# Value chunks by half the rows, later modulations and a moved context load in a fused two-block transformer kernel

## The chip, the cores and the metric

The kernel runs on one core of a Trainium2 chip. The metric is the device time of one execution in microseconds (us). Runs of the kernel before gave 777.11, 778.62 and 779.36 us; the median is 778.62 us.

## The reference

The program computes two blocks over a sequence of 256 tokens with 1024 features, in 32-bit floats. The first block modulates a normalised x by shift, scale and gate vectors, which come from a condition vector through a large matrix. It projects the result to queries, keys and values of two attention branches of 8 heads each and to two gates. Branch a is softmax attention with a bias that depends on distance; branch b is a stick-breaking attention. The gated sum of both goes through an output matrix, and a feed-forward network with a short causal convolution follows:

```python
mod = silu(c) @ w_ada + b_ada                       # 6 vectors of 1024
h = rms_norm(x, g_mix) * (1 + sc_m) + sh_m
qa, ka, va, qb, kb, vb, gate_logits = split(h @ w_in)   # 6 x 512, 2048
g_a, g_b = split(sigmoid(gate_logits))
x = x + gt_m * ((g_a * (attn_a @ w_br_moba) + g_b * (attn_b @ w_br_sb)) @ w_out)
x = x + gt_f * ffn(rms_norm(x, g_ffn) * (1 + sc_f) + sh_f)
```

The second block has an even layer (a long convolution, a Fourier mix, gates) and an odd layer (a short convolution and window attention, with keys and values of a context beside its own). Each has its own modulation. In the even layer and for the odd layer's scale and shift there are two condition vectors, one for x and one for a context of 256 tokens, which runs through the even layer too.

## The kernel before, in words

**Weights.** All weights are cut into chunks of 128 partitions x 2048 numbers (1 MB). `stream_order` (line 69) writes the order of one single stream: 93 chunks of the projections ("lin"; the first two are loaded apart) and 48 chunks of the modulation matrices ("mod"). SyncE loads the stream in this order into four slots of `raw` (line 330); a load waits until the chunk four places earlier has been used. A lin chunk takes three steps: ScalarE casts it to `w_hi` (line 390), VectorE subtracts to get the rest `w_lo` (line 902), and TensorE multiplies it three times (line 1471: hi x hi, hi x lo, lo x hi), so that the product has nearly full 32-bit precision. Both `w_hi` and `w_lo` have three slots. A mod chunk is no work for TensorE: VectorE multiplies it with a condition vector and sums along the row (line 869, two instructions per vector), with `w_lo` of the next lin chunk as its scratch. Modulations below 24 and from 44 on have one vector; those from 24 to 43 have two and cost four such instructions. On VectorE the modulations that stand ahead of a lin chunk in the stream run just ahead of its subtraction (`split`, line 889).

**Stages.** The order is: head (8 modulations, norm of x, chunks 0 and 1 without splitting), the query stage (chunks 0 to 11, `LIN_QKV`), the gate stage (12 to 19, `LIN_GATE`), the branches (20 to 23), the output (24 to 27), the feed-forward network (28 to 60), the even layer (`LIN_EIN` on) and the odd layer (`LIN_OIN` on).

**Query stage.** Chunks 0 to 3 are queries and keys of branch a, 4 and 5 its values, 6 to 9 and 10, 11 the same of branch b. Each chunk holds 1024 rows by 256 columns. Queries and keys come out as features by tokens (`features`, line 1480). Values come out as tokens by features (`tokens`, line 1493): h is the stationary operand and the chunk the moving one, 256 columns wide. Chunks alternate between PSUM banks 0 and 1, and ScalarE copies each to `proj` (`take_out`, line 464). TensorE waits for the copy two chunks back, and ahead of the gate stage for all twelve (line 1660).

**Gate stage.** Eight gate chunks are interleaved with the attention of four head pairs. At an even chunk TensorE does the scores of branch a for the next pair, with a bias table of each head added by a matmul (`moba_scores`, line 1599; the bias at lines 1610 and 1611), then the exponents of branch b. At an odd chunk it transposes the softmax (line 1633), does values and the scores of branch b. VectorE does, at an even chunk, the row maxima (line 1005), one modulation, the normalising (lines 1011 and 1016), any further modulation and the subtraction; at an odd chunk the low part of the last pair's output (line 1022), one modulation, the softplus (line 1047), any further modulation and the subtraction. The bias tables lie in a scratch tensor in memory, `diff`, and ScalarE loads them head by head into three slots (`load_trev`, line 444): three in the query stage, the next as scores are done. ScalarE also loads the context (line 492), after its last query-stage copy; both kinds of load share its DMA queue. x is loaded by SyncE (line 339). `xs` holds x and the context side by side, per row tile 256 columns of each.

**Feed-forward, even and odd layer.** Per step c of the network a value-half and a gate-half chunk are multiplied, VectorE adds the convolution's taps (lines 1111 and 1116), and the product goes through a down chunk. Modulations stand ahead of some down chunks and of the first and the last gate-half chunk. In the odd layer window attention runs in eight pairs (`W_PAIRS`): scores (line 1970), exponentials on ScalarE (line 811), normalising, transposes, values, with one lin chunk in each; ScalarE casts the chunk of two later just ahead of the exponentials. Four modulations stand ahead of the odd layer's chunks 4 to 7.

Of the kernel before, what the change touches and what calls it, by code (L numbers as in the profile page):

```python
# [13 lines left out]
P = 128  # L14
# [111 lines left out]
def build(nc, xs_d, cond_d, vec_d, rel_d, w_d, fw_d, c0_d, c1_d, c2_d, c3_d, diff_d, out_d):  # L126
    ctx = ExitStack()
    with ctx:
# [17 lines left out]
        xs = sb("xs", [P, KT, 2 * T])  # L146
# [29 lines left out]
        h_first = xs[:, :, T:2 * T]  # L176
# [144 lines left out]
        def _(sp):  # L321
# [50 lines left out]
        def _(act):  # L372
# [31 lines left out]
            def square(name, k):  # L404

                s = NORMS[name][1]
                nc.scalar.activation(square_tmp(name)[:, k, :], xs[:, k, s * T:(s + 1) * T],  # L407
# [83 lines left out]

            act.dma_start(xs[:, :, T:2 * T], xs_d[:, :, T:2 * T]).then_inc(sem("ctx_loaded"), 16)
# [342 lines left out]
            for k in range(KT):  # L835
                act.wait_ge(sem("oout_evac"), k + 1)
                square("last", k)
                nc.scalar.activation(last_x[:, k, :], xs[:, k, 0:T], ACT.Copy,
# [5 lines left out]
        def _(dve):  # L844
# [79 lines left out]
            def norm(name, coefs_before, rstd_of=None, ks=range(KT), between=None):  # L924
# [6 lines left out]
                for i in range(len(ks) + 2):  # L931
                    if i == len(ks) and between:
                        between()
                    if i < len(ks):
                        k = ks[i]
                        nc.vector.scalar_tensor_tensor(norm_tmp[:, k, :], xs[:, k, s * T:(s + 1) * T],  # L936
# [19 lines left out]
            def first_scaled(p0, p1, done, count):  # L956
# [9 lines left out]
                for k in range(2 * p0, 2 * p1):  # L966
                    nc.vector.scalar_tensor_tensor(norm_tmp[:, k, :], xs[:, k, 0:T], coef[:, k:k + 1], rstd[:, 0:T],
# [112 lines left out]
            for i in range(4):  # L1080
# [10 lines left out]
                for t in range(2):  # L1091
# [6 lines left out]
                    nc.vector.scalar_tensor_tensor(xs[:, k, 0:T], src, shift_col(ADA_GT_M, k),  # L1098
                                                   xs[:, k, 0:T], ALU.mult, ALU.add).then_inc(sem("out_evac"), 1)
# [72 lines left out]
            for k in range(KT):  # L1172
                if k % 2 == 0:
                    if k < 6:
                        dve.wait_ge(sem("down_bank"), k // 2 + 1)
                    else:
                        dve.wait_ge(sem("lin_done"), LIN_OPEN + LIN_EIN)
                nc.vector.scalar_tensor_tensor(xs[:, k, 0:T], wide[:, k // 2, (k % 2) * T:(k % 2 + 1) * T],
                                               shift_col(ADA_GT_F, k), xs[:, k, 0:T], ALU.mult,
# [73 lines left out]
            for k in range(KT):  # L1253
                nc.vector.scalar_tensor_tensor(xs[:, k, 0:T], xs[:, k, 0:T], col("g_final", k), rstd_x,
# [43 lines left out]
            def eout_evac(i, t, s):  # L1298

                c, k = eout_k(i, t, s)  # L1300
                nc.vector.scalar_tensor_tensor(xs[:, k, c], wide[:, 2 * (i % 2) + t, c], shift_col(E_GT, k, s),  # L1301
                                               xs[:, k, c], ALU.mult, ALU.add).then_inc(sem("eout_evac"), 1)
# [133 lines left out]
            for i in range(4):  # L1436
                if i < 3:
                    dve.wait_ge(sem("lin_done"), LIN_OPEN + LIN_OOUT + i + 1)
                for t in range(2):
# [6 lines left out]
                    nc.vector.scalar_tensor_tensor(xs[:, k, 0:T], src, shift_col(O_GT, k),  # L1446
                                                   xs[:, k, 0:T], ALU.mult, ALU.add).then_inc(sem("oout_evac"), 1)
# [751 lines left out]
```

## Time and profile before

| | |
|---|---|
| median of three runs | 778.62 us |
| the profiled execution, its own time | 784.57 us |
| its span, first to last instruction | 782.8 us |
| TensorE busy (PE) | 760.3 us, 97% |
| VectorE busy (DVE) | 643.3 us, 82% |
| ScalarE busy (ACT) | 386.4 us, 49% |
| DMA moved | 154.94 MB, mean 198 GB/s |
| granted TensorE clock, mean | 0.986 of full speed |

Each row of the section on rows below is from that one execution; times are from the start of its span. PE is TensorE's matmuls, PEld its weight loads, DVE VectorE, ACT ScalarE; a q behind the name is the engine's sequencer, which issues DMAs. L1471 is line 1471 of the kernel. PEclk is the granted clock as a share of full speed. A matmul of 32-bit floats that is not split appears as two instructions. The busy time of matmuls is modelled, so starts are read rather than ends.

### The profile page before, as it was taken

The page shows a single profiled execution, that of the slowest core. Times are in us where ns is not written, and L with a number is a line of the kernel's source. Part 1 is how long each engine was busy: PE and PEld are TensorE (multiplying, and loading weights), DVE is VectorE, ACT ScalarE, POOL GpSimd, SP SyncE. Part 2 cuts the span into 40 slices and gives each one's busy share as a digit, 9 for nine tenths or more (in the row PEclk, how much of TensorE's full clock was granted, in tenths as well). Part 3 has the DMA queues.
Part 4 walks back from the last instruction along what each step waited for, and adds up shares of the span by engine and source line. Part 5 has one row for each costly group of instructions (what it writes and reads, how often), then busy time and mean ns, then how long its engine had stood idle before and what let it go on. Part 6 is the DMA issues. An engine that isn't in the chain of part 4 may idle for free.

```text
span 782.8 us, 13021 instructions
## 1 busy us (share of the span) xinstructions
PE 760.3 (97%) x5414; PEld 696.0 (89%) x5414; DVE 643.3 (82%) x1030; ACT 386.4 (49%) x530; POOL 1.3 (0%) x10
## 2 busy tenths in 40 slices
PE   8999997999999999999999999999999999899996
PEld 3699986999999999999999998888777899899995
DVE  5887784995897898999988769999989977976753
ACT  4544454557447545554537532321464355445752
POOL 0000000000000000000000000000000000000000
PEclk9899998999999999999999999999999999999998
DMA  9999995765563567656656251212105542854101
GB/s 356 418 392 385 359 384 208 254 228 194 190 254 128 208 224 264 260 221 238 248 214 216 81 187 56 97 66 107 55 0 214 213 149 95 321 179 144 58 2 54
DMA packets 25927, 154.94 MB, mean 198 GB/s; under 512 B 2660, under 2 KB 7309, under 8 KB 7821
## 3 DMA queue, kind: packets, MB, share of 16 engines
q1 hardware_dynamic: 22940, 150.37, 51.9%
q10 hardware_dynamic: 2930, 3.76, 1.5%
q8 instruction: 42, 0.69, 0.3%
q14 instruction: 15, 0.12, 0.0%
HBM read 153.06 MB, written 1.06 MB: 197 GB/s over the span
## 4 chain that ended last, share of the span: by engine, by line
PE 84%; DVE 7%; DMA 5%; ACT 2%; issue 1%; SPq 1%; DVEq 0%; ACTq 0%
PE psum L1471 70%; DMA consts<-diff 3%; DMA raw<-in_w 2%; DVE w_lo L902 2%; DVE w_lo L869 2%; PE psum L1506 1%; PE psum L1558 1%; PE psum L1806 1%; PE psum L1994 1%; PE psum L1970 1%; PE psum L1982 1%; PE psum L1792 1%; PE psum L1656 1%; DVE att L936 1%; PE psum L1641 1%
## 5 line engine op out<-in xcount | busy, mean ns | idle before, releaser
L1471 PE MATMUL psum<-h_hi,w_hi 128*128 128x256 f32 (+1 forms) x1296 | 392.1, 303 | 2.0 <-DVE arena L1116 0.8
L1471 PE MATMUL psum<-h_lo,w_hi 128*128 128x256 f32 (+1 forms) x1296 | 387.5, 299 | 0.0
L1471 PE MATMUL psum<-h_hi,w_lo 128*128 128x256 f32 (+1 forms) x1296 | 387.4, 299 | 0.0
L1471 PEld LDWEIGHTS psum<-h_hi,w_hi 128*128 128x128 f32 x1296 | 248.2, 192 | 12.9 <-issue 2.6
L1471 PEld LDWEIGHTS psum<-h_lo,w_hi 128*128 128x128 f32 x1296 | 248.4, 192 | 8.1 <-issue 0.5
L1471 PEld LDWEIGHTS psum<-h_hi,w_lo 128*128 128x128 f32 x1296 | 248.2, 192 | 7.5
L902 DVE TENSOR_TENSOR w_lo<-raw,w_hi 128x2048 fp32r<-128x2048 f32 x90 | 206.0, 2289 | 28.3 <-ACT w_hi L390 27.4
L390 ACT CAST w_hi<-raw 128x2048 fp32r<-128x2048 f32 x90 | 171.5, 1907 | 44.5 <-DMA raw<-in_w 39.8
L869 DVE SCALAR_TENSOR_TENSOR w_lo<-raw,cond 128x1024 fp32r<-128x1024 f32 x88 | 104.2, 1221 | 8.3 <-PE psum L1471 7.5
L869 DVE SCALAR_TENSOR_TENSOR w_lo<-raw,arena 128x1024 fp32r<-128x1024 f32 x48 | 56.8, 1220 | 8.7 <-ACT arena L440 6.9
L595 ACT ACTIVATE arena<-psum,vec 128x256 f32<-128x256 f32 x44 | 22.5, 566 | 58.6 <-DVE g_lo L1132 54.3
L1194 DVE SCALAR_TENSOR_TENSOR arena<-att,vec,arena 128x256 f32<-128x256 f32 x116 | 47.0, 480 | 0.1
L1471 PE MATMUL psum<-g_hi,w_hi 128*128 128x256 f32 x160 | 45.5, 285 | 0.0
L1471 PE MATMUL psum<-g_lo,w_hi 128*128 128x256 f32 x160 | 45.3, 283 | 0.0
L1471 PE MATMUL psum<-g_hi,w_lo 128*128 128x256 f32 x160 | 45.3, 283 | 0.0
L407 ACT ACTIVATE att<-xs 128x256 f32<-128x256 f32 x32 | 12.4, 412 | 44.3 <-DVE xs L1301 24.0
L1471 PEld LDWEIGHTS psum<-g_hi,w_hi 128*128 128x128 f32 x160 | 30.7, 192 | 0.1
L1471 PEld LDWEIGHTS psum<-g_lo,w_hi 128*128 128x128 f32 x160 | 30.7, 192 | 0.0
L1471 PEld LDWEIGHTS psum<-g_hi,w_lo 128*128 128x128 f32 x160 | 30.7, 192 | 0.0
L1111 DVE SCALAR_TENSOR_TENSOR arena<-psum,vec,arena 128x255 f32<-128x255 f32 x44 | 19.2, 477 | 10.7 <-ACT arena L595 10.7
L424 ACT ACTIVATE h_hi<-att,modv 128x256 fp32r<-128x256 f32 x48 | 22.6, 504 | 8.4 <-DVE att L936 8.4
L1194 DVE SCALAR_TENSOR_TENSOR att<-arena,att 128x256 f32<-128x256 f32 x56 | 22.5, 480 | 0.0
(234 smaller groups left out, 764.4 us busy)
## 6 DMA issues: line engine op xcount, KB each, us to landing
raw<-in_w SPq DMA_DIRECT2D x139, 1024.0 KB, 4.9
arena<-in_w SPq DMA_DIRECT2D x2, 1024.0 KB, 12.0
xs<-in_xs SPq DMA_DIRECT2D x1, 1024.0 KB, 10.0
consts<-diff ACTq DMA_DIRECT2D x8, 128.0 KB, 8.7
xs<-in_xs ACTq DMA_DIRECT2D x1, 1024.0 KB, 21.8
out<-xs SPq DMA_DIRECT2D x2, 384.0 KB, 2.8
consts<-in_c ACTq DMA_DIRECT2D x1, 512.0 KB, 3.5
arena<-in_c ACTq DMA_DIRECT2D x1, 448.0 KB, 3.2
```

The source lines that it names most:

```text
L390: nc.scalar.copy(w_hi[:, slot, :], raw[:, rslot, :]).then_inc(sem("hi_done"), 1)
L407: nc.scalar.activation(square_tmp(name)[:, k, :], xs[:, k, s * T:(s + 1) * T], ACT.Square).then_inc(sem(f"sq_{name}"), 1)
L424: nc.scalar.activation(h_hi[:, k, s * T:(s + 1) * T], norm_tmp[:, k, :], ACT.Identity, bias=shift_col(sh, k, v), scale=1.0).then_inc(sem(" ...
L595: nc.scalar.activation(dst[:, t, :], (src or bank[which])[:, t * T:(t + 1) * T], ACT.Identity, bias=col("b_conv", tile), scale=col("w_conv ...
L869: last = nc.vector.scalar_tensor_tensor(w_lo[:, slot, D * t:D * (t + 1)], raw[:, rslot, D * t:D * (t + 1)], 1.0, c, ALU.mult, ALU.mult, ac ...
L902: nc.vector.tensor_tensor(w_lo[:, slot, :], raw[:, rslot, :], w_hi[:, slot, :].bitcast(F32), ALU.subtract).then_inc(sem("lo_done"), 1)
L936: nc.vector.scalar_tensor_tensor(norm_tmp[:, k, :], xs[:, k, s * T:(s + 1) * T], coef[:, at + k:at + k + 1], rstd_of, ALU.mult, ALU.mult). ...
L1111: me.mark(nc.vector.scalar_tensor_tensor(dst[:, t, 1:T], src[:, t * T:(t + 1) * T - 1], col("w_conv", 44 + tile), dst[:, t, 1:T], ALU.mult ...
L1194: nc.vector.scalar_tensor_tensor(out, src, weight, acc, ALU.mult, ALU.add).then_inc(sem("conv_tap"), 1)
L1471: last = mm(out, w[a], x[b], start=start and n == 0, stop=stop and n == 2, skip_group_check=skip)
L1506: last = mm(bank[2 + s][:, s * T:(s + 1) * T], ones, square_tmp(name)[:, k, :], start=(k == 0), stop=(k == KT - 1))
L1558: last = mm(halves(bank[j])[m], w_first[:, j, a:a + P], h_first[:, k, :], start=(k == 0 and m == 0), stop=(k == KT - 1), skip_group_check= ...
```

## The change

- The order of the stream: modulations follow chunks 2, 4, 6, 8 and 10 of the query stage (before: each from 2 to 11). In the gate stage one follows chunk 12, two follow each of 13 to 18, one follows 19 and 20 each. One modulation leaves the feed-forward network's last gate-half chunk and goes ahead of chunk 2 of the even layer. Four in the odd layer go ahead of its chunks 7 to 10 (before: 4 to 7).
- A value chunk holds 512 rows by 512 columns: the two chunks of a branch are the two halves of the sum over rows. They add up in PSUM banks 6 and 7, and ScalarE copies them out after the second one, in two parts. The waits for copies are counted anew: TensorE waits for ten ahead of the gate stage and for all twelve at the second gate chunk.
- `xs` is laid out as all of x, then all of the context. The loads of x and of the context and the stores of the output are then one contiguous piece per partition each (8 KB and up to 3 KB) and no longer pieces of 1 KB.
- ScalarE issues the context load at the fifth gate chunk, behind the bias tables' loads of that chunk.

```diff
@@ stream_order
-        n = int(j >= 2) if j < LIN_GATE else 0 if j == LIN_GATE else 2 if j in (LIN_GATE + 2, LIN_GATE + 4) else int(j <= LIN_BR)
+        n = int(j % 2 == 0) if j < LIN_GATE else 2 if LIN_GATE < j < LIN_GATE + 7 else int(j <= LIN_BR)
...
-        n = int(j in [ffn_down(c) for c in range(1, FF_STEPS - 3)] + [ffn_up(0) + 1, ffn_up(10) + 1])
+        n = int(j in [ffn_down(c) for c in range(1, FF_STEPS - 3)] + [ffn_up(0) + 1])
...
-        n = 2 if j == LIN_EOUT + 4 else int(j == LIN_EIN + 3 or LIN_EOUT < j < LIN_EOUT + 4 or LIN_OIN + 4 <= j < LIN_OIN + 8)
+        n = 2 if j == LIN_EOUT + 4 else int(j in (LIN_EIN + 2, LIN_EIN + 3) or LIN_EOUT < j < LIN_EOUT + 4 or LIN_OIN + 7 <= j < LIN_OIN + 11)
@@ build
-        xs = sb("xs", [P, KT, 2 * T])
+        xs = sb("xs", [P, 2, KT, T])
...
-                    sp.dma_start(xs[:, :, 0:T], xs_d[:, :, 0:T]).then_inc(sem("x_loaded"), 16)
+                    sp.dma_start(xs[:, 0, :, :].rearrange("p k n -> p (k n)"), xs_d[:, 0, :]).then_inc(sem("x_loaded"), 16)
...
-                sp.dma_start(out_d[:, a:b, :], xs[:, a:b, 0:T]).then_inc(sem("stored"), 16)
+                sp.dma_start(out_d[:, a * T:b * T], xs[:, 0, a:b, :].rearrange("p k n -> p (k n)")).then_inc(sem("stored"), 16)
@@ scalar: take_out
-                act.wait_ge(sem("lin_done"), LIN_OPEN + j + 1)
-                nc.scalar.activation(proj[:, j, :], bank[j % 2][:, :], ACT.Copy,
-                                     scale=QK if j % 6 < 2 else 1.0).then_inc(sem("proj_evac"), 1)
+                for m in range(2 if j % 6 == 5 else 0):
+                    if m:
+                        act.wait_ge(sem("lin_done"), LIN_OPEN + j + 1)
+                    else:
+                        act.wait_ge(sem("values_half"), j // 6 + 1)
+                    nc.scalar.copy(proj[:, j - 1:j + 1, T * m:T * (m + 1)], wide[:, 2 + m, :].rearrange("p (c n) -> p c n", c=2)
+                                   ).then_inc(sem("proj_evac"), 1)
+                if j % 6 < 4:
+                    act.wait_ge(sem("lin_done"), LIN_OPEN + j + 1)
+                    nc.scalar.activation(proj[:, j, :], bank[j % 2], ACT.Copy,
+                                         scale=QK if j % 6 < 2 else 1.0).then_inc(sem("proj_evac"), 1)
...
-            act.dma_start(xs[:, :, T:2 * T], xs_d[:, :, T:2 * T]).then_inc(sem("ctx_loaded"), 16)
...
                         load_trev(n - 1)
+                if h == 4:
+                    act.dma_start(xs[:, 1, :, :].rearrange("p k n -> p (k n)"), xs_d[:, 1, :]).then_inc(sem("ctx_loaded"), 16)
                 if h % 2 == 0:
                     probabilities(p)
@@ tensor
-            def tokens(j, slot, outs, a):
-
+            def value_rows(j):
+
+                half = j % 2
                 pe.wait_ge(sem("lo_done"), j + 1 - AS_LOADED)
                 for m in range(2):
-                    for k in range(KT):
-                        last = triple(outs[m], hhl(k, a + P * m, P), whl(slot, 256 * k, 256), k == 0, k == KT - 1)
+                    for k in range(4):
+                        last = triple(wide[:, 2 + m, :], hhl(4 * half + k, P * m, P), whl(j % SPL, 512 * k, 512),
+                                      half == 0 and k == 0, half == 1 and k == 3)
+                    if half and m == 0:
+                        last.then_inc(sem("values_half"), 1)
                 last.then_inc(sem("lin_done"), 1)
...
             for j in range(AS_LOADED + 1, LIN_GATE):
-                pe.wait_ge(sem("proj_evac"), j - 1)
                 if j % 6 < 4:
+                    pe.wait_ge(sem("proj_evac"), j - 3 if j in (6, 7) else j - 1)
                     features(j, j % SPL, halves(bank[j % 2]), 0, T)
                 else:
-                    tokens(j, j % SPL, halves(bank[j % 2]), 0)
+                    if j == 10:
+                        pe.wait_ge(sem("proj_evac"), 6)
+                    value_rows(j)
...
-            pe.wait_ge(sem("proj_evac"), 12)
+            pe.wait_ge(sem("proj_evac"), LIN_GATE - 2)
...
+                    if h == 1:
+                        pe.wait_ge(sem("proj_evac"), LIN_GATE)
                     transposed_probs(p)
@@ kernel
-            lin += k8(part[b + n])
+            lin += k8(part[b + n]) if n < 2 else k4(part[b + n][:512]) + k4(part[b + n][512:])
```

Every other edit writes `xs[:, k, 0:T]` as `xs[:, 0, k, :]` and the context's part as `xs[:, 1, k, :]`, and packs the input and unpacks the output to match.

## Rows read from the trace of the kernel before

**Rows 1.** The page, parts 1 and 4: TensorE's busy time; the last chain by engine.

```profile
PE 760.3 (97%) x5414; PEld 696.0 (89%) x5414; DVE 643.3 (82%) x1030; ACT 386.4 (49%) x530; POOL 1.3 (0%) x10
...
PE 84%; DVE 7%; DMA 5%; ACT 2%; issue 1%; SPq 1%; DVEq 0%; ACTq 0%
```

**Rows 2.** Waits of TensorE, whole span: line, waited for, total us, times, longest us.

```profile
PE psum L1610 <- DMA consts<-diff: 5.8, 1, 5.8
...
PE psum L1970 <- ACT att L811: 2.3, 1, 2.3
PE psum L1471 <- DVE arena L1116: 0.8, 1, 0.8
...
PE psum L1605 <- ACT arena L467: 0.7, 1, 0.7
```

**Rows 3.** Stretches: us, engines' busy us (instructions), PEclk, DMA share, GB/s.

```profile
39.81:97.70 57.89, 57.85 (x481) 57.49 (x479) 47.07 (x53) 26.66 (x25) 0.00 (x0) 1.00 0.99 378
...
122.51:126.89 4.38, 4.38 (x18) 3.86 (x19) 2.70 (x5) 1.64 (x8) 0.00 (x0) 0.60 0.27 74
...
461.00:547.00 86.00, 86.00 (x381) 71.22 (x380) 83.81 (x175) 23.38 (x18) 0.00 (x0) 1.00 0.30 109
...
678.40:682.40 4.00, 4.00 (x21) 3.31 (x22) 3.93 (x8) 1.91 (x2) 0.00 (x0) 0.57 0.98 346
```

**Rows 4.** VectorE's timeline, gate stage and even layer: start, us, instruction, idle before it.

```profile
154.48 1.22 DVE L869 SCALAR_TENSOR_TENSOR w_lo<-raw,cond 128x1024 fp32r<-128x1024 f32 x1
...
159.18 0.95 DVE L1047 SCALAR_TENSOR_TENSOR att<-psum,att 128x768 f32<-128x768 f32 x1
160.05 2.28 DVE L902 TENSOR_TENSOR w_lo<-raw,w_hi 128x2048 fp32r<-128x2048 f32 x1
163.39 1.02 DVE L1005 TENSOR_REDUCE small<-psum 128x2 f32<-128x256 f32 x2 [1.06 <-PE psum L1611]
...
169.24 1.01 DVE L1016 TENSOR_SCALAR att<-att,small 128x128 f32<-128x128 f32 x4
...
454.74 1.23 DVE L869 SCALAR_TENSOR_TENSOR w_lo<-raw,cond 128x1024 fp32r<-128x1024 f32 x1 [7.50 <-PE psum L1471]
```

**Rows 5.** ScalarE's timeline: context load's issue; first exponential of the third head pair.

```profile
97.70 0.63 ACTq L492 DMA_DIRECT2D xs<-in_xs  x1
...
145.41 0.37 ACT L500 ACTIVATE att<-psum,small 128x128 f32<-128x128 f32 x1 [3.70 <-DVE small L1005]
```

**Rows 6.** DMA issues of 98 to 120 us: count, size, median us to landing.

```profile
raw<-in_w SPq DMA_DIRECT2D x6, 1024.0 KB, 7.9
xs<-in_xs ACTq DMA_DIRECT2D x1, 1024.0 KB, 21.8
```

**Rows 7.** The chain that ended last, in order of time: start us, us, what.

```profile
1.19 0.42 SPq L330
1.66 1.86 SPq L339
3.56 1.54 SPq L330
...
100.81 21.65 DMA consts<-diff
...
170.85 0.66 PE psum L1633 x6
...
396.70 2.30 DVE w_lo L869 x4
...
668.66 6.39 DMA raw<-in_w
```

**Rows 8.** DMA issues of the head, second weight load, x, the load behind it.

```profile
raw<-in_w SPq DMA_DIRECT2D x1, 1024.0 KB, 7.5
xs<-in_xs SPq DMA_DIRECT2D x1, 1024.0 KB, 10.0
...
raw<-in_w SPq DMA_DIRECT2D x1, 1024.0 KB, 10.6
```

More of the change, by code:

```diff
@@ L175, in build @@
         gain_col = small[:, 48:56]
-        h_first = xs[:, :, T:2 * T]
+        h_first = xs[:, 1, :, :]
         w_first = arena[:, 4096:8192].rearrange("p (j n) -> p j n", n=CHUNK)
@@ L837, in _ @@
                 square("last", k)
[L838 removed]
+                nc.scalar.activation(last_x[:, k, :], xs[:, 0, k, :], ACT.Copy,
                                      scale=col("final_norm", k)).then_inc(sem("last_scaled"), 1)
@@ L935, in norm @@
                         k = ks[i]
-                        nc.vector.scalar_tensor_tensor(norm_tmp[:, k, :], xs[:, k, s * T:(s + 1) * T],
+                        nc.vector.scalar_tensor_tensor(norm_tmp[:, k, :], xs[:, s, k, :],
                                                        coef[:, at + k:at + k + 1], rstd_of,
@@ L966, in first_scaled @@
                 for k in range(2 * p0, 2 * p1):
-                    nc.vector.scalar_tensor_tensor(norm_tmp[:, k, :], xs[:, k, 0:T], coef[:, k:k + 1], rstd[:, 0:T],
+                    nc.vector.scalar_tensor_tensor(norm_tmp[:, k, :], xs[:, 0, k, :], coef[:, k:k + 1], rstd[:, 0:T],
                                                    ALU.mult, ALU.mult).then_inc(sem("normed"), 1)
@@ L1097, in _ @@
                     src = halves(bank[i % 2])[t] if k < 7 else bank[0][:, 0:T]
-                    nc.vector.scalar_tensor_tensor(xs[:, k, 0:T], src, shift_col(ADA_GT_M, k),
-                                                   xs[:, k, 0:T], ALU.mult, ALU.add).then_inc(sem("out_evac"), 1)
+                    nc.vector.scalar_tensor_tensor(xs[:, 0, k, :], src, shift_col(ADA_GT_M, k),
+                                                   xs[:, 0, k, :], ALU.mult, ALU.add).then_inc(sem("out_evac"), 1)
                 if i == 1:
@@ L1177, in _ @@
                         dve.wait_ge(sem("lin_done"), LIN_OPEN + LIN_EIN)
-                nc.vector.scalar_tensor_tensor(xs[:, k, 0:T], wide[:, k // 2, (k % 2) * T:(k % 2 + 1) * T],
-                                               shift_col(ADA_GT_F, k), xs[:, k, 0:T], ALU.mult,
+                nc.vector.scalar_tensor_tensor(xs[:, 0, k, :], wide[:, k // 2, (k % 2) * T:(k % 2 + 1) * T],
+                                               shift_col(ADA_GT_F, k), xs[:, 0, k, :], ALU.mult,
                                                ALU.add).then_inc(sem("ffn_down_evac"), 1)
@@ L1253, in _ @@
             for k in range(KT):
-                nc.vector.scalar_tensor_tensor(xs[:, k, 0:T], xs[:, k, 0:T], col("g_final", k), rstd_x,
+                nc.vector.scalar_tensor_tensor(xs[:, 0, k, :], xs[:, 0, k, :], col("g_final", k), rstd_x,
                                                ALU.mult, ALU.mult).then_inc(sem("final_scaled"), 1)
@@ L1300, in eout_evac @@
                 c, k = eout_k(i, t, s)
-                nc.vector.scalar_tensor_tensor(xs[:, k, c], wide[:, 2 * (i % 2) + t, c], shift_col(E_GT, k, s),
-                                               xs[:, k, c], ALU.mult, ALU.add).then_inc(sem("eout_evac"), 1)
+                nc.vector.scalar_tensor_tensor(xs[:, s, k, :], wide[:, 2 * (i % 2) + t, c], shift_col(E_GT, k, s),
+                                               xs[:, s, k, :], ALU.mult, ALU.add).then_inc(sem("eout_evac"), 1)
             dve.wait_ge(sem("final_scaled"), KT)
@@ L1445, in _ @@
                     src = halves(bank[i % 2])[t] if k < 7 else bank[0][:, 0:T]
-                    nc.vector.scalar_tensor_tensor(xs[:, k, 0:T], src, shift_col(O_GT, k),
-                                                   xs[:, k, 0:T], ALU.mult, ALU.add).then_inc(sem("oout_evac"), 1)
+                    nc.vector.scalar_tensor_tensor(xs[:, 0, k, :], src, shift_col(O_GT, k),
+                                                   xs[:, 0, k, :], ALU.mult, ALU.add).then_inc(sem("oout_evac"), 1)
                     if k == 3:
@@ L1458, in _ @@
             for q, (a, b) in enumerate(LAST_PARTS):
-                nc.vector.tensor_tensor(xs[:, a:b, 0:T], last_x[:, a:b, :], rstd[:, 0:T].rearrange("p (k n) -> p k n", k=1).to_broadcast([P, b - a, T]),
+                nc.vector.tensor_tensor(xs[:, 0, a:b, :], last_x[:, a:b, :], rstd[:, 0:T].rearrange("p (k n) -> p k n", k=1).to_broadcast([P, b - a, T]),
                                         ALU.mult).then_inc(sem("last_done"), 1)
@@ L2128 @@
     x, cx = a["x"][0], a["ctx_2"][0]
-    xs = np.concatenate([x.T.reshape(8, P, T), cx.T.reshape(8, P, T)], 2).transpose(1, 0, 2)
+    xs = np.stack([z.T.reshape(8, P, T).transpose(1, 0, 2).reshape(P, KT * T) for z in (x, cx)], 1)
     wi = a["w_in"][0]
@@ L2194 @@
     diff = nc.dram_tensor("diff", (8, 384), F32).ap()
-    out = nc.dram_tensor("out", (P, KT, T), F32, kind="ExternalOutput").ap()
+    out = nc.dram_tensor("out", (P, KT * T), F32, kind="ExternalOutput").ap()
     build(nc, *aps, diff, out)
     r = run(nc, [{"in_" + k: v for k, v in arrays.items()}], core_ids=[0])
-    return r.results[0]["out"].transpose(2, 1, 0).reshape(1, T, D)
+    return r.results[0]["out"].reshape(P, KT, T).transpose(2, 1, 0).reshape(1, T, D)
```

2 lines of the change are left out of this document (1 added, 1 removed).

## The prediction

> **What bounds the kernel now.** I read the page first. TensorE is busy in 97% of the span, and the chain that ended last lies on it for 84% [rows 1]. So an edit pays only where TensorE waits, where it runs at the lower clock, or where its own work shrinks. Next I read who TensorE waited for [rows 2]. Four waits matter, and each touches an edited line. The first matmul on a head's bias table (line 1610) waits 5.8 us for the load of that table from the scratch tensor. The window scores (line 1970) wait 2.3 us for ScalarE's exponentials. A projection matmul waits 0.8 us for VectorE's convolution. The first scores of the gate stage (line 1605) wait 0.7 us for the last query-stage evacuation (line 467). Then I read the granted clock where long waits end: 0.60 in the 4.38 us after the 5.8 us wait and 0.57 in the 4.00 us after the 2.3 us wait [rows 3], so TensorE fell from its upper level, 2.4 GHz, to the lower, 1.2 GHz. Last I read VectorE in the gate stage instruction by instruction, since that is where work is added [rows 4].
>
> **Value chunks.** The four value chunks go from 192 matmuls of 256 columns to 96 of 512. In the query stage 481 matmuls of 256 columns took 57.89 us, 0.1204 each, with TensorE busy throughout; later, 381 matmuls of 512 columns took 86.00 us, 0.2257 each [rows 3]. 192 x 0.1204 = 23.1 and 96 x 0.2257 = 21.7: **-1.4 us**. The bounds are 0 (a matmul twice as wide takes twice as long) and 1.4; I take the row, which is this form on this line. The Trainium skill ("TensorE: Matmul & The Clock Gate", section "Wait — 56ns, not 53.3ns?") gives a fixed cost of about 2.5 ns per bf16 matmul at full clock beside its columns. By it 96 matmuls fewer would save an estimated 0.24 us, and the sum would be 1.2 us smaller. The rows show 15 ns per pair (2 x 0.1204 - 0.2257), and they decide.
>
> The evacuations stay four ScalarE copies of 512 columns. They now come from two banks of their own, so the scores need only what was evacuated before the last value chunk, and the 0.7 us wait goes [rows 2]: **-0.7 us**. The new wait for the last copies stands at the second gate chunk, a chunk of matmuls later, and nothing queues behind it.
>
> **The context load.** ScalarE issues it at 97.70 [rows 5], ahead of two bias-table loads, as eight pieces of 1 KB per partition. It lands after 21.8 us, and weight loads meanwhile take 7.9 [rows 6]. The bias load, released at 100.81, lands 21.65 us later [rows 7]: it is stuck behind the context load in ScalarE's queue, and this is what TensorE waits for. In the changed kernel the context load is issued in the fifth gate chunk, after the last bias load, in whole rows. The wait goes, **-5.8 us**, and with it the low clock behind it: 4.38 us at 0.60 lost 0.40 x 4.38, **-1.8 us**. The issue at its new place is covered by 3.70 us in which ScalarE waits for the row maxima [rows 5]. Its reader, the squares of the context, comes after the gate stage. What is late next is VectorE, below.
>
> **The head.** The x load is issued at 1.66 and lands after 10.0 us, so at 11.7; the weight load ahead of it lands at 1.19 + 7.5 = 8.7 and the one behind at 3.56 + 10.6 = 14.2 [rows 7, 8]. In 1 KB pieces it takes 3.0 us of a queue in which an equal weight load takes 2.5; in whole rows it should take 2.5. The first modulations wait for the loads behind it: **-0.5 us** (between 0 and 0.5). The output stores also become whole rows; their last landing could come 0 to 0.3 us earlier, and I take 0. The tensors keep 256 adjacent columns per instruction, so reading xs costs what it did.
>
> **The modulation of the feed-forward end.** Modulation 37 moves from before the last gate-half chunk to the even stage. It has two vectors, and it stands on VectorE's chain at 396.70, ahead of the convolution for which TensorE waits 0.8 us [rows 2, 7]: **-0.8 us**, since only that wait can shrink. At its new place it costs 4.7 us of VectorE (next part); there VectorE idles 7.50 us before its next modulation, waiting for TensorE [rows 4], and the chunk is not due until that wait ends: 0. Its load goes with it, one step behind freed slots.
>
> **The four modulations of the odd stage** move three chunks later. Before the first window scores, two single-vector ones leave VectorE (2.4 us each), and their loads leave SP's queue. Now the weight load that ScalarE must cast before the first exponentials is issued only when a modulation and a split have freed its slot: 6.39 us on the chain [rows 7]. Without the modulations its slot, four loads back, is that of a chunk split before the rotary work and no longer that of one split after a modulation; so it is there in time, and the 2.3 us wait goes: **-2.3 us**; the low clock behind it lost 0.43 x 4.00: **-1.7 us**. They land in window pairs 1 to 4, where TensorE has matmuls to cover 2.4 us of VectorE: 0.
>
> **Five modulations enter the gate stage.** By the new order 13 precedes the second gate chunk, two precede each chunk from 14 to 19, and one each 20 and 21. Those from 24 on have two vectors. A two-vector one costs 4.70 us (154.48 to 159.18 [rows 4]); two single ones cost as much. So chunks 14 to 18 now carry what 18 and 19 carried before, and there TensorE did not wait [rows 2]: 0. Chunk 19 is the exception: it carries 24 and 25, 9.4 us, and the second stands between the softplus at 159.18 and the subtraction. The subtraction then ends not at 160.05 + 2.28 = 162.3 but at 167.0. Queued behind it are the row maxima of the last head pair, which ran at 163.39 [rows 4]: 3.6 us late. One two-vector modulation later comes the normalising, which ended at 169.24 + 1.01 = 170.25; TensorE's transposes began at 170.85 [rows 7]. They would start at 173.85: **+3.0 us**. The bounds are 0 and 5.5 (the third rival). A wait of 2.3 us was followed by the low clock [rows 2, 3], so I expect it here too: **+1.7 us** (bounds 0 and 1.7).
>
> **Sum.** 1.4 + 0.7 + 5.8 + 1.8 + 0.5 + 0.8 + 2.3 + 1.7 = 15.0 us gone, 3.0 + 1.7 = 4.7 new: 10.3 us. The profiled execution took 784.57 us, 782.8 of it span, so the changed one should show a span near 772.5. The median of the runs is 778.62, 5.95 below the profiled execution; applied to it the sum gives **768.3 us**.
>
> **Rivals.**
> First, the wait at the last transposes comes without the low clock: 766.6. For it: one wait of 2.3 us is little to judge by; against it: that wait is the nearest in length, and the low clock followed. 25%, against 42% for the forecast.
> Second, VectorE catches up and no wait arises: 763.6. Against it: its 1.06 us of idle before the maxima is already spent in my 3.6 [rows 4]. 10%.
> Third, the context load at its new place slows the weights. While it was in flight weight loads took 7.9 us [rows 6]; a megabyte occupies the queues for 2.5 us, so the modulations of chunk 19 could come that much later and the wait grow to 5.5: 770.8. 10%. The Trainium skill ("DMA: Bandwidth & Descriptors", section "Queues, rings and completion order") says that each DMA engine takes turns between queues, packet by packet. By that rule the context load gets its turns beside the weights wherever it is issued, which speaks for this rival; the weight loads' 7.9 us agree.
> Fourth, the runs lack part of the waits that the profile shows. If all 5.95 us lay in them: 774.3. 7%.
> Fifth, slower than before: VectorE becomes the bound of the gate stage. Its place is the normalising of each of four head pairs; it decides once the row maxima start over 0.6 us late (170.85 less 170.25) in every pair, not only the last. Three more waits of 3.0 with 1.7 each add 14.1 us: 782.4. Against it: chunks 18 and 19 carried the same load without a TensorE wait. 3%.
> Sixth, the change does not do what it says: the bias load is slow by itself, so that its 5.8 + 1.8 us stay, and the context load collides as well (2.5): 778.4. Against it: the loads' order in ScalarE's queue [rows 5, 7]. 3%.
>
> **How the numbers follow.** The likeliest case gives 768.3. The range runs from 763.0 (second rival, less 0.3 for the stores, rounded out) to 772.5 (third rival, without the value-chunk gain, rounded up); it leaves out the last three rivals and some of the edges. A measurement of this kernel tells about 0.3%, 2.3 us, from no change. The first four rivals and the forecast are faster: 94%; the sixth is the same: 3%; the fifth is slower: 3%.
>
> **What would show it.** In the changed profile: no wait on the bias-table load in the first half of the gate stage and full clock there; no wait at the first window scores; matmuls of 512 columns in the value chunks at some 0.226 us each; a wait of about 3 us at the last pair's transposes, released by the normalising, after two two-vector modulations in a row; no new wait in the even stage. I would be wrong if TensorE waits at earlier transposes too, if the bias load still lands late, or if the modulations' loads come late in the gate stage.

## The result, and the profile after

The changed kernel took 773.6 us (median of 14 runs, 772.1 to 774.69) against 776.92 us for the kernel before, run beside it (14 runs, 775.26 to 782.6): a ratio of 0.9944 over the single runs, 95% interval 0.9923 to 0.9965 (the two medians alone give 0.9957). It is faster, by some 0.5%, and the forecast of 768.3 with its range of 763.0 to 772.5 is missed.

The profiled execution took 774.69 us, the longest of the 14. Two lines of its page, TensorE's busy time and the last chain by engine, answer to [rows 1]:

```profile
PE 757.2 (98%) x5318; PEld 689.4 (89%) x5318; DVE 644.2 (83%) x1030; ACT 386.5 (50%) x530; POOL 1.3 (0%) x10
...
PE 92%; DVE 4%; DMA 2%; ACT 1%; issue 1%; SPq 0%; DVEq 0%
```

Its span is 772.8 us; the prediction named 772.5 for it. The chain now lies on TensorE for 92% instead of 84%. The waits of TensorE (line, waited for, total us, times, longest us) answer to [rows 2]:

```profile
PE psum L1547 <- DMA arena<-in_cond: 3.5, 1, 3.5
PE psum L1647 <- DVE att L1024: 3.3, 1, 3.3
PE psum L1570 <- ACT xs L431: 0.8, 1, 0.8
```

All four waits of [rows 2] are gone: the bias table, the window scores, the convolution, the last query-stage copy. One has come, 3.3 us at line 1647, the transposes (line 1633 before), released by VectorE's normalising. The other two lines shown are of the head; the kernel before has them too. The stretches answer to [rows 3]: a pair of value chunks, the gate stage where the bias table had been late, the stretch behind the new wait, the first window scores (us, busy us of PE, PEld, DVE, ACT and POOL with their instructions, PEclk, DMA share, GB/s):

```profile
50.72:61.62 10.90, 10.90 (x50) 9.01 (x49) 9.13 (x7) 4.91 (x4) 0.00 (x0) 1.00 0.95 365
118.00:128.00 10.00, 10.00 (x89) 9.35 (x88) 9.41 (x18) 6.74 (x8) 0.00 (x0) 1.00 0.98 381
163.70:169.10 5.40, 5.40 (x28) 3.97 (x29) 3.86 (x3) 1.62 (x3) 0.00 (x0) 0.50 0.80 297
665.00:671.00 6.00, 6.00 (x51) 5.82 (x52) 4.47 (x7) 2.78 (x7) 0.00 (x0) 1.00 0.70 206
```

The clock is full in three of these stretches; behind the new wait it is 0.50, the lower level of 1.2 GHz. The same pair of value chunks in the kernel before:

```profile
51.31:62.83 11.52, 11.52 (x98) 11.52 (x97) 9.59 (x11) 4.81 (x4) 0.00 (x0) 1.00 0.97 362
```

48 matmuls fewer per pair save 11.52 - 10.90 = 0.62 us, and the two pairs 1.2 us.

The chain of the changed kernel up to the new wait, in order of time (start us, us, what), answers to [rows 4, 7]; the line ahead of it is the subtraction, from VectorE's timeline:

```profile
154.57 2.29 DVE L910 TENSOR_TENSOR w_lo<-raw,w_hi 128x2048 fp32r<-128x2048 f32 x1
```

```profile
156.78 1.01 DVE small L1013 x2
157.79 2.30 DVE w_lo L877 x4
...
160.11 2.38 DVE w_lo L877 x4
162.49 0.10 DVE small L1019
...
162.82 0.82 DVE att L1024 x3
...
163.68 1.54 PE psum L1647 x6
```

The row maxima at 156.78 stand right behind the delayed subtraction, a two-vector modulation of 4.7 us (2.30 + 2.38) follows, then the normalising, then TensorE. This is the wait that the prediction described. The loads of the bias tables issued from 96 to 102 us, then the weights and the context issued from 134 to 147 us (count, KB, median us to landing) answer to [rows 6]:

```profile
consts<-diff ACTq DMA_DIRECT2D x2, 128.0 KB, 3.0
```

```profile
raw<-in_w SPq DMA_DIRECT2D x4, 1024.0 KB, 9.9
xs<-in_xs ACTq DMA_DIRECT2D x1, 1024.0 KB, 12.8
```

So the mechanisms in this profile are those of the forecast. What was left was to find where the five missing microseconds are: the experiments ask first how much of the kernel before's waits its usual runs have.

### The profile page after: what moved, and what is told of

It reads as the page before. It is cut to its first block, busy times and chain, and to the rows that moved or that the text cites. A ratio compares the mean times of both kernels' runs of the same rounds, so it can differ in the third digit from the quotient of the medians.

```text
span 772.8 us, 12823 instructions
## 1 busy us (share of the span) xinstructions
PE 757.2 (98%) x5318; PEld 689.4 (89%) x5318; DVE 644.2 (83%) x1030; ACT 386.5 (50%) x530; POOL 1.3 (0%) x10
## 4 chain that ended last, share of the span: by engine, by line
PE 92%; DVE 4%; DMA 2%; ACT 1%; issue 1%; SPq 0%; DVEq 0%
PE psum L1479 78%; DVE w_lo L877 2%; DMA raw<-in_w 2%; PE psum L1518 1%; PE psum L1570 1%; PE psum L1822 1%; PE psum L1986 1%; PE psum L2010 1%; PE psum L1998 1%; PE psum L1808 1%; PE psum L1670 1%; PE psum L1635 1%; PE psum L1647 0%; PE psum L1790 0%; PE psum L1787 0%
## 6 DMA issues: line engine op xcount, KB each, us to landing
xs<-in_xs ACTq DMA_DIRECT2D x1, 1024.0 KB, 12.8
```

## The experiments

### The kernel before, profiled once more

No edit.

> The kernel before, unchanged, for another profile. If the 5.8 us wait on the bias table and the low clock behind it are in every execution (theory A, the forecast's), the new profile shows a wait of 5 to 6 us at the bias matmul and its time is about 7 us above what the gate stage needs, 777 to 785 us in all. If the wait varies from execution to execution and the first profile caught a long one (theory B, the fourth rival), this profile shows a much shorter wait or a span nearer to 775 us, and the granted clocks of the single runs differ by several thousandths.

Measured: 777.51 us (776.52 to 780.47, 10 runs), ratio 1.0006 (0.9979 to 1.0032). Its profile (779.13 us, span 777.3), the waits of TensorE, then the chain at the bias table, the stretch around it, and the DMA issues while the context load was in flight:

```profile
PE psum L1970 <- ACT att L811: 2.5, 1, 2.5
...
PE psum L1610 <- DMA consts<-diff: 1.7, 1, 1.7
```

```profile
100.99 17.53 DMA consts<-diff
```

```profile
98.00:128.00 30.00, 27.77 (x224) 25.42 (x226) 22.97 (x35) 15.49 (x29) 0.00 (x0) 1.00 0.93 347
```

```profile
q1 hardware_dynamic: 872, 6.35, 79.2%
q10 hardware_dynamic: 1321, 1.30, 20.6%
...
xs<-in_xs ACTq DMA_DIRECT2D x1, 1024.0 KB, 20.3
```

The bias table is waited for 1.7 us here and 5.8 in [rows 2]; no low clock follows it. The table landed after 17.53 us instead of 21.65 [rows 7]. The wait at the window scores is nearly the same in both (2.3 and 2.5 us). In all, the kernel before ran 68 times beside the others, median 776.8 us, from 775.01 to 785.15: two runs lay above 780. The execution of [rows 1], at 784.57, was an exception, and the median of 778.62 came from three runs. That the program's own overhead would make up the 5.95 us between profile and median is out: own time less span is 1.8 us in both profiles (784.57 - 782.8, 779.13 - 777.3).

### Only the context load moved

```diff
-            act.dma_start(xs[:, :, T:2 * T], xs_d[:, :, T:2 * T]).then_inc(sem("ctx_loaded"), 16)
...
+                if h == 4:
+                    act.dma_start(xs[:, :, T:2 * T], xs_d[:, :, T:2 * T]).then_inc(sem("ctx_loaded"), 16)
```

> The kernel before with one edit: the context load, still in pieces of 1 KB, is issued at the fifth gate chunk. Theory A: 7 us less, ratio 0.991. Theory B: the profile shows no wait on the bias table, but the median falls by 0 to 3 us only, ratio 0.996 to 1.000, because typical runs of the kernel before have little of the wait. If the load in 1 KB pieces collides with the weights at its new place (third rival), the gate stage has a new VectorE wait of about 2.5 us.

Measured: 776.72 us (775.31 to 777.54, 10 runs), ratio 0.9995 (0.9981 to 1.0009). One of its waits, then two stretches: where the bias table had been late, and behind the wait shown:

```profile
PE psum L1970 <- ACT att L811: 2.2, 1, 2.2
```

```profile
98.00:128.00 30.00, 29.55 (x245) 27.15 (x246) 23.04 (x37) 16.74 (x31) 0.00 (x0) 1.00 0.89 317
670.50:674.00 3.50, 3.39 (x16) 2.57 (x17) 3.43 (x7) 1.83 (x3) 0.00 (x0) 0.53 1.01 370
```

TensorE doesn't wait for the bias table, the clock is full there, and yet the median is that of the kernel before. No new wait offsets the gain: this profile's span is 775.0 us, and the run of the kernel before at its median of 776.71 has a span of 774.9. So a usual run of the kernel before is as long as one without the wait, and the term of 5.8 + 1.8 us is worth nothing in a median run. The move can only take away the rare long ones; none of its ten runs lies above 777.54.

### Only the value chunks

The value-chunk part of the change; two of its places:

```diff
-                    for k in range(KT):
-                        last = triple(outs[m], hhl(k, a + P * m, P), whl(slot, 256 * k, 256), k == 0, k == KT - 1)
+                    for k in range(4):
+                        last = triple(wide[:, 2 + m, :], hhl(4 * half + k, P * m, P), whl(j % SPL, 512 * k, 512),
+                                      half == 0 and k == 0, half == 1 and k == 3)
...
-            pe.wait_ge(sem("proj_evac"), 12)
+            pe.wait_ge(sem("proj_evac"), LIN_GATE - 2)
```

> The kernel before with the value chunks of the change alone. Both theories: 1.4 us less for the matmuls and 0.7 us less for the wait ahead of the gate stage, ratio 0.997, 774.6 us beside a median of 776.7. By the page's fixed cost per matmul it would be 0.2 and 0.7 us, ratio 0.999. In the profile a value chunk takes 24 times 0.226 us, 5.4 us, instead of 5.8.

Measured: 777.84 us (772.21 to 785.09, 12 runs), ratio 0.9999 (0.9971 to 1.0026): the 774.6 that both theories gave is missed. Its profile (782.57 us): a wait of TensorE, the stretch behind it, the DMA issues around it.

```profile
PE psum L1624 <- DMA consts<-diff: 7.9, 1, 7.9
```

```profile
122.60:128.40 5.80, 5.79 (x21) 5.25 (x22) 4.07 (x11) 2.41 (x9) 0.00 (x0) 0.50 0.18 45
```

```profile
q1 hardware_dynamic: 1107, 8.00, 75.7%
q10 hardware_dynamic: 1326, 1.31, 15.7%
...
xs<-in_xs ACTq DMA_DIRECT2D x1, 1024.0 KB, 25.9
```

Here the wait on the bias table came back in full, 7.9 us, with the low clock behind it, and 1107 weight pieces passed while the context load landed. The lowest runs, 772.2, are as short as those of the next version, which has no such wait. So the wait is real and its size changes by the execution; over the profiles with the load at its old place in 1 KB pieces it is 0 (the odd-layer version below), 1.7, 5.8 and 7.9 us. That it makes the spread here is what the next version tests.

### The value chunks with the context load moved

The two edits above together.

> The kernel before with the value chunks of the change and the context load at the fifth gate chunk, nothing else. Theory A (the value chunks pay in full, and what made the runs of the value chunks alone scatter from 772 to 785 us is the bias table waiting behind the context load): without that load in front the runs lie close together, within 3 us, no wait on the bias table stands in the profile, and the time is 2.1 us under the kernel before (1.4 from the halved fixed cost, 0.7 from the wait before the gate stage): some 774.6, ratio 0.997. By the Trainium skill's 2.5 ns of fixed cost it would be 0.9 us less and 0.999. Theory B (the value chunks themselves scatter, by the order in which their operands come): the spread stays at 10 us or more with the context load moved, and the time is that of the kernel before.

Measured: 772.73 us (772.25 to 773.38, 6 runs), ratio 0.9949 (0.9935 to 0.9964). Theory A's spread is there, 1.1 us, and no wait on the bias table. The gain is 4.1 us and not 2.1. A part of it is another wait: TensorE's wait at the window scores, the load that it goes back to, and the stretch behind it:

```profile
PE psum L1986 <- ACT att L819: 1.3, 1, 1.3
```

```profile
659.00 5.39 DMA raw<-in_w
```

```profile
667.70:671.00 3.30, 3.28 (x28) 2.91 (x28) 3.23 (x5) 1.14 (x2) 0.00 (x0) 1.00 0.90 330
```

With the context load alone moved this wait was 2.2 us with a clock of 0.53 behind it (3.5 x 0.47 = 1.6 us lost); here it is 1.3 with full clock. 1.2 (matmuls) + 0.7 (wait ahead of the gate stage) + 0.9 + 1.6 = 4.4, against 4.0 between the two medians and 4.4 between the two spans. Why the weight load took 5.39 us and not the 6.39 of [rows 7] is open: nothing in the edit touches it. It is no matter of one execution, though: in the profile of the value chunks alone the load took 4.80 us, the wait was 0.7 us and the clock full, while the four profiles with the old value chunks and the old place of these modulations have loads of 6.27 to 6.54 and waits of 2.2 to 2.5 us.

The context load's move, worth nothing on the kernel before, is worth 5.1 us on top of the value chunks (777.84 to 772.73). Nine of the twelve runs of the value chunks alone lie above all six of this version, and the one of the nine that was profiled shows the wait on the bias table. Why that wait would come more often with the value chunks than in the kernel before is open.

### Only the four odd-layer modulations

```diff
-        n = 2 if j == LIN_EOUT + 4 else int(j == LIN_EIN + 3 or LIN_EOUT < j < LIN_EOUT + 4 or LIN_OIN + 4 <= j < LIN_OIN + 8)
+        n = 2 if j == LIN_EOUT + 4 else int(j == LIN_EIN + 3 or LIN_EOUT < j < LIN_EOUT + 4 or LIN_OIN + 7 <= j < LIN_OIN + 11)
```

> The kernel before with one edit: the four modulations of the odd layer stand ahead of its chunks 7 to 10. Both theories: the 2.3 us wait at the window scores goes and the low clock behind it too, 4.0 us less, ratio 0.995. If this wait too is one that typical runs lack, the median stays within 1 us, ratio 0.999 to 1.000.

Measured: 773.27 us (772.64 to 773.66, 4 runs), ratio 0.9956 (0.9942 to 0.9971): 3.4 us of the 4.0 forecast (2.3 + 1.7). The stretch around the window scores:

```profile
660.00:690.00 30.00, 30.00 (x257) 27.73 (x256) 26.07 (x45) 17.62 (x31) 0.00 (x0) 1.00 0.64 244
```

TensorE is busy through all of it at full clock. In this execution the context load, in its old place and in 1 KB pieces, landed after 14.2 us, and nothing waited for the bias table.

### The changed kernel once more

No edit.

> The changed kernel, unchanged, for another profile beside the versions below. The 3.3 us wait at the last transposes comes from the order of VectorE's work and not from a transfer, so it should be there again at 3.0 to 3.5 us; the low clock behind it may be long, short or missing, which would explain why its runs lie in steps from 772.1 to 774.7.

Measured: 773.79 us (772.16 to 774.81, 5 runs), ratio 0.996 (0.9945 to 0.9975). The profiled one took 772.16. Its wait at the transposes, and the stretch that was at 0.50 in the changed kernel's first profile:

```profile
PE psum L1647 <- DVE att L1024: 3.3, 1, 3.3
```

```profile
163.70:169.10 5.40, 5.40 (x49) 4.75 (x50) 5.17 (x7) 3.87 (x6) 0.00 (x0) 1.00 0.91 325
```

The wait is the same and the clock is full. The 14 runs beside the result lie in three groups: four at 772.1 to 772.3, seven at 773.5 to 773.8, three at 774.5 to 774.7. The profile without the low clock lies in the lowest, and the one with 5.4 us at 0.50 in the highest: by the clock that costs 0.50 x 5.4 = 2.7 us, and the two times differ by 2.5. No profile shows the middle one, where the median lies; it is 1.4 us above the lowest.

### One and two modulations fewer ahead of the last transposes

One modulation more in the query stage, after chunk 11; then another, after chunk 9. Each takes one out of the gate stage:

```diff
-        n = int(j % 2 == 0) if j < LIN_GATE else 2 if LIN_GATE < j < LIN_GATE + 7 else int(j <= LIN_BR)
+        n = int(j % 2 == 0 or j == 11) if j < LIN_GATE else 2 if LIN_GATE < j < LIN_GATE + 6 else int(j <= LIN_BR)
```

```diff
-        n = int(j % 2 == 0) if j < LIN_GATE else 2 if LIN_GATE < j < LIN_GATE + 7 else int(j <= LIN_BR)
+        n = int(j % 2 == 0 or j in (9, 11)) if j < LIN_GATE else 2 if LIN_GATE < j < LIN_GATE + 5 else int(j <= LIN_BR)
```

> The changed kernel with one more modulation left in the query stage (after its chunk 11): chunk 18 then carries one single-vector and one two-vector modulation, chunk 19 one of two vectors. If lateness on VectorE at the row maxima is what makes the wait, VectorE is 2.4 us late at chunk 18, half of it is made up at chunk 19, and the transposes wait 0 to 0.5 us: 768.7 to 769.3 us. If any chunk with more than 4.7 us of modulations makes TensorE wait, the wait is 2 us and more: 770.5 us or above.

> The changed kernel with two more modulations left in the query stage (after its chunks 9 and 11), so that no gate chunk carries more than two single-vector modulations or one of two vectors. If the wait at the last transposes (3.3 us in the profile) is due to the two two-vector modulations ahead of chunk 19, it goes, and the low clock behind it: 3 to 5 us below the changed kernel, 768 to 770 us. If something else makes that wait, the time stays at 773 to 774 us.

Measured: 769.17 us (769.11 to 769.22, 4 runs), ratio 0.9895 (0.988 to 0.991), with six; 768.72 us (768.7 to 769.09, 4 runs), ratio 0.99 (0.9885 to 0.9915), with seven. With six, TensorE's waits from 140 to 200 us and the start of the last transposes in the chain:

```profile
PE psum L1647 <- DVE att L1024: 0.2, 1, 0.2
```

```profile
159.80 0.81 DVE att L1024 x3
...
160.66 0.87 PE psum L1647 x6
```

With seven, the longest wait of TensorE behind the head and the stretch of the transposes:

```profile
PE psum L1479 <- DVE h_lo L1275: 0.5, 1, 0.5
```

```profile
160.00:180.00 20.00, 20.00 (x169) 18.31 (x168) 12.97 (x18) 13.19 (x15) 0.00 (x0) 1.00 0.62 212
```

Taking one two-vector modulation from the path brings the normalising 3 us forward and the wait from 3.3 to 0.2 us; the second takes the rest. The four runs of each lie within 0.4 us. Both beat the kernel before, by 7.6 and 8.0 us, and the changed kernel, by 4.4 and 4.9. The query stage pays nothing for the modulations left in it: from its first split matmul to the first scores of the gate stage TensorE takes 57.2 us with seven, 56.7 with six, 56.9 with five (the changed kernel) and 57.0 with all ten (the value chunks with the context load moved).

### The context load back at its old place, in whole rows

The version with seven, its load moved back:

```diff
+            act.dma_start(xs[:, 1, :, :].rearrange("p k n -> p (k n)"), xs_d[:, 1, :]).then_inc(sem("ctx_loaded"), 16)
...
-                if h == 4:
-                    act.dma_start(xs[:, 1, :, :].rearrange("p k n -> p (k n)"), xs_d[:, 1, :]).then_inc(sem("ctx_loaded"), 16)
```

> The version with seven modulations in the query stage, but with the context load issued where the kernel before issues it, ahead of the two bias loads, in whole rows. If the place in the queue alone makes the bias load late (the forecast's reason), it lands 15 us or more after its issue again and TensorE waits 1 to 6 us at the bias matmul in the profile. If the 1 KB pieces made the load slow, it lands within 10 us of its issue, the bias load with it, there is no wait, and the median is that of the version with the late load, 768.7 us within 0.5.

Measured: 768.71 us (768.66 to 769.58, 4 runs), ratio 0.9892 (0.9877 to 0.9907): that of its parent, 768.72. The DMA issues of 95 to 104 us:

```profile
xs<-in_xs ACTq DMA_DIRECT2D x1, 1024.0 KB, 6.9
consts<-diff ACTq DMA_DIRECT2D x2, 128.0 KB, 4.9
```

The load lands after 6.9 us, the tables behind it after 4.9, and nothing waits for them. So the later place is not needed where the load is in whole rows, as the whole rows were not needed at the later place. This version also has seven modulations in the query stage and not ten, so fewer weight loads beside the context's; the next one has all ten, but not the value chunks.

### Only the whole rows

The kernel before with x and the context as whole rows, in loads, tensors and stores; the tensor and the two loads:

```diff
-        xs = sb("xs", [P, KT, 2 * T])
+        xs = sb("xs", [P, 2, KT, T])
...
-                    sp.dma_start(xs[:, :, 0:T], xs_d[:, :, 0:T]).then_inc(sem("x_loaded"), 16)
+                    sp.dma_start(xs[:, 0, :, :].rearrange("p k n -> p (k n)"), xs_d[:, 0, :]).then_inc(sem("x_loaded"), 16)
...
-            act.dma_start(xs[:, :, T:2 * T], xs_d[:, :, T:2 * T]).then_inc(sem("ctx_loaded"), 16)
+            act.dma_start(xs[:, 1, :, :].rearrange("p k n -> p (k n)"), xs_d[:, 1, :]).then_inc(sem("ctx_loaded"), 16)
```

> The kernel before with the whole-row layout of the change for x, the activations, the context's load at its old place and the output, nothing else. Theory A (the long runs come from the context load in 1 KB pieces): the context lands within 8 us of its issue, no wait on the bias table, no run above 779, and the time is 0.5 to 1 us under the kernel before by the earlier x alone: ratio 0.999. Theory B (the long runs have another cause): single runs above 780 stay, and the bias table is waited for in some profile.

Measured: 775.65 us (774.18 to 777.1, 12 runs), ratio 0.9985 (0.9975 to 0.9996): 1.2 us less, a little above theory A's 0.5 to 1, and the interval (0.3 to 1.9 us) holds both. The DMA queues and issues while the context load was in flight:

```profile
q1 hardware_dynamic: 432, 3.15, 68.2%
q10 hardware_dynamic: 331, 1.23, 30.0%
...
xs<-in_xs ACTq DMA_DIRECT2D x1, 1024.0 KB, 11.6
consts<-diff ACTq DMA_DIRECT2D x2, 128.0 KB, 12.5
```

The context took 11.6 us, longer than theory A's 8 and than the 6.9 above, and the tables behind it 12.5; still nothing waited for them. No run is above 779, but none of the kernel before's 17 beside it was either, so on the long runs only the profile, one execution, speaks for theory A. The traces show where the 1.2 us lie. The first split projection matmul starts at 38.76 us here and at 39.46 to 39.55 in the four other profiles of the kernel before and of its versions with the old value chunks; from the last such matmul to the end of the span it takes 8.5 us here and 9.0 there. So it is some 0.7 us of the head and 0.5 us of the stores.

## Why the prediction was wrong

**The step that failed** is the part on the context load: "The wait goes, -5.8 us, and with it the low clock behind it ... -1.8 us". The mechanism is right, and the experiment with the value chunks alone shows the wait once more, at 7.9 us. But these 7.6 us belong to the profiled execution and not to the median run: the second profile of the kernel before has 1.7 us without a low clock, and taking the wait away left the median at 776.72 against 776.71. The prediction then compounded this by taking a sum made on an execution of 784.57 from a median of 778.62, as if both had the same waits. The span forecast for the changed kernel's profile came out (772.5 against 772.8); the time did not. Without the 7.6 us the working gives 776.8 - (10.3 - 7.6) = 774.1, against 773.6 measured. None of the prediction's signs of being wrong came: all three look at the changed kernel, and the error lay in the kernel before.

The two profiles side by side show that the sum itself held. The starts are those of TensorE's matmuls, in us:

| from, to | before | changed | difference | forecast |
|---|---|---|---|---|
| start of the span, first split projection | 39.46 | 38.75 | -0.7 | -0.5 |
| to the first scores of the gate stage | 58.88 | 56.91 | -2.0 | -2.1 |
| to the scores of the last head pair | 62.58 | 54.75 | -7.8 | -7.6 |
| to the feed-forward network | 75.00 | 80.93 | +5.9 | +4.7 |
| to the even layer | 191.25 | 190.15 | -1.1 | -0.8 |
| to the first window scores | 241.71 | 241.74 | 0.0 | 0 |
| to the last window scores | 63.90 | 59.99 | -3.9 | -4.0 |
| to the end of the span | 50.0 | 49.6 | -0.4 | 0 |

No row is off by more than 1.2 us, and that most is the new wait with its low clock. Only the third row holds a gain that usual runs of the kernel before have no room for.

**The rival that came** is the fourth, "the runs lack part of the waits that the profile shows", at 774.3. I gave it 7%. The 5.95 us between the profiled execution and the median stood in the table, and the largest single wait was a DMA's, the term that differed most between executions. That 774.3 lies so near is partly luck: it starts from a median of three runs that is 1.8 us too high and leaves out 5.95 us of waits where 7.6 were missing, and the two nearly cancel.

**Value chunks.** Forecast 1.4, by trace 1.2 us (2 x 0.62); the 0.7 us wait ahead of the gate stage is gone and no new one came at the second gate chunk. The rows give (11.52 - 10.90) / 48 = 13 ns per matmul saved, the forecast had 15. The 2.5 ns of the Trainium skill ("TensorE: Matmul & The Clock Gate", section "Wait — 56ns, not 53.3ns?") would make an estimated 0.12 us per pair; the runs differ from it, and the measurement decides for matmuls of this form. What the 13 ns are, no run tells: TensorE's weight loads fill the pair of 256 columns (PEld 11.52 of 11.52 us) and not that of 512 (9.01 of 10.90), so they may be the weight load's and not a cost of each matmul.

**Head, feed-forward, odd layer.** The whole rows gave 1.2 us where 0.5 stood: 0.7 in the head, and 0.5 at the stores, which the forecast put at 0 and bounded by 0.3. The 0.8 us wait for the convolution is gone and the even stage has no new wait: right, by the trace alone, since no run moved that modulation by itself. The odd layer measured 3.4 us between medians for 4.0; by the trace it is 3.9.

**The new wait.** Forecast 3.0 us at the last transposes, released by the normalising; measured 3.3 in both profiles. Its low clock was forecast as 1.7 us in every run; it costs 2.7 in one profile and nothing in the other; the groups of the median and the lowest differ by 1.4. The forecast and the first rival are thus both there, by the execution. That the wait comes from the two-vector modulation in front, and is not a load's, the version with six shows: 0.2 us.

**The other rivals.** VectorE did not catch up (second). The context load at its new place was in flight while weight loads took 9.9 us, slower than [rows 6]'s 7.9, but the chain to the wait holds VectorE's work alone and the wait stayed at 3.3 and not 5.5 (third). No earlier pair waits (fifth), and the bias load is quick, 3.0 us (sixth).

**The sum as measured.** From the 776.7 us of the kernel with only its context load moved: 1.2 + 0.7 + 1.2 + 0.8 + 3.4 = 7.3 us gone, 3.3 + 1.4 new: 774.1, against 773.6. Without the new wait 769.4, against 768.7 with seven. The terms close to within 0.7 us. The move of the five modulations into the gate stage has no gain in this sum, and the starts show none: TensorE was already busy throughout the query stage [rows 3].

## What to carry to other kernels

Before a wait of one profiled execution is priced into a median, compare that execution's time with the spread of the runs: here it was the slowest of all but one of the kernel before, and its largest wait, a DMA's, explained why. Before two gains are added, ask whether one hides the other: the value chunks paid only once the bias table was in time. A second profile of the same kernel costs little and here showed 1.7 us in place of 5.8. And where work is moved into a stage with slack, look for the last item that stands between the two engines: one modulation less ahead of the last transposes was worth 4.4 us, and the rest of that move shows no gain.

## What was not expected of the hardware

**How long a transfer takes depends on what flies beside it, and perhaps on its pieces.** The context load is 1 MB in either layout. Like is compared with like at its old place in the stream of the kernel before: 14.2, 20.3 and 21.8 us in 1 KB pieces, 11.6 us in whole rows, in one profile. Around the slowest flight of all, 25.9 us with the value chunks alone, 1107 weight pieces of 8 KB passed beside 1326 smaller ones of the context's queue; beside the whole rows that took 11.6 us it was 432. But at the later place 1 KB pieces took only 8.6 and 8.8 us, with one weight load issued in that time,

```profile
xs<-in_xs ACTq DMA_DIRECT2D x1, 1024.0 KB, 8.6
```

and whole rows in the changed stream 9.7 to 12.8 us, with two to four. In either layout the time goes with the weight loads that were issued during the flight: 6.9 to 8.8 us with one, 9.7 to 14.2 with two to four, 20.3 to 25.9 with six or seven. A longer flight also meets more of them, so this alone does not tell cause from effect. The Trainium skill ("DMA: Bandwidth & Descriptors", section "Queues, rings and completion order") says that a DMA engine takes turns between queues, a packet at a time. The counts at the old place fit turns that go by pieces and not by bytes, but no run shows the turns themselves. What makes the same load take 14 us in one execution and 26 in another is open; no experiment tried it.

**The same wait is followed by the low clock in one execution and not in the next.** The 3.3 us at the transposes gave 0.50 over the next 5.4 us in one profile of the changed kernel and 1.00 in the other. The waits of 2.2 to 2.5 us at the window scores were followed by the low clock in all four profiles that have them (0.57 in [rows 3], 0.53 with the context load moved); the 1.7 us at the bias table and the 1.3 us at the window scores with the value chunks as well were followed by full clock. What decides at 3.3 us is open.
